# Retention ahead of the Fourier branch in a hybrid diffusion layer, with norm, contexts and gate moved into the heads

## The chip, the cores and the metric

The kernel runs on the eight cores of one Trainium2 chip, with no exchange between them. Each core takes two of the sixteen batches. The metric is device microseconds of the slowest core.

## The reference

One layer. From c and c_ctx adaLN gives shift, scale and gate. For each batch:

```python
h   = modulate(rms_norm(x, g_pre), shift, scale)         # x 2048 x 1024
h_c = modulate(rms_norm(ctx, g_pre), shift_c, scale_c)   # ctx 256 x 1024
f_in, f_gate, q, k, v, r_gate = split(h @ w_in)          # 6 x 512 columns
_, _, k_c, v_c, ... = split(h_c @ w_in)                  # final states of both directions: st_fwd, st_bwd
ret = bidirectional_retention(rotary(q), rotary(k), v, decay, st_fwd, st_bwd)   # 4 heads of 128, chunks of 128
ret = group_norm(ret) * gn_gain * silu(r_gate)
fou = (real(fft2(f_in, over the tokens and each group of 128 channels)) @ w_fourier) * silu(f_gate)
y   = concat(fou, ret) @ w_out
out = x + gate * rms_norm(y, g_post)
```

## The kernel before, in words

Each engine has a program of its own (sp_program, pool_program, pe_program, act_program, dve_program); they meet at semaphores only (Queue.wait_ge, line 129), and each engine runs its instructions in the written order. PSUM has eight banks of 512 f32 columns. A bank's next user waits for the event that frees it (Banks, line 139); banks 2 and 3 are handed out in turn by a ring (Ring, line 151), by TensorE and the readers alike.

Order of the work for batch 0: **norm** of x, sixteen tiles of 128 tokens in four groups (PE lines 508 to 524, ACT 839 to 891, DVE 1096 to 1136): ACT squares with a sum, Sqrt, VectorE reciprocal, half of the scalings on each, eight transposes a tile (line 520), and eight evictions a group that apply scale and shift and write hT (channels on partitions). The adaLN matmuls (line 531) come behind group 0 and need all of w_ada. Then **fourier(0)**: sixteen products of stride 16 over tokens (fproj, line 545: eight matmuls of 512 columns), evicted by VectorE as U (line 1153), a first-stage matmul each (st1, line 551), evicted by ACT as X, and shuffled to other partitions by an SP DMA of 128 KB (line 389); between them sixteen gate projections (fgate, line 558). Then E and S2 (lines 562 to 577), the second stage, and G (lines 579 to 587), the channel products, which VectorE multiplies into the silu of the gate. Then **context(0), context(1)** (norm of 256 tokens, k and v of all heads at line 619, states S0 at 629) and **gate** (line 640, a row replicated over 128 partitions). Then **retention(0)** and **out(0)**.

Retention goes by retention_order (line 776): heads n = 0 to 3, each of 20 slots. Slots 0 to 15 hold a projection P (line 649, eight matmuls of 384 columns, banks 0 and 1 in turn, evicted by ACT), slots 16 to 19 the gates RG (line 656, eight of 512). Around them two tables place the rest. EARLY belongs to the same head: R (rotary, four VectorE steps), X (eight transposes, line 666; ACT evicts, and makes the decayed copies KFB), QD, KV (line 676, chunk products), ST (state steps on VectorE, line 1074 from line 1238, one after another, each cast by GpSimd at line 485), SC (scores, line 685), PT (VectorE). LATE belongs to the head before: the rest of KV, ST, SC and PT in slots 0 to 6, O (lines 695 to 697) in slots 4 to 8, BN (statistics, line 1251), T in slot 10 (mean and variance, with rsqrt at line 1082 as a chain of VectorE steps), N (ACT) in slots 12 to 15, OTp (transposes, line 705) and OT. In n = 4 only LATE of head 3 is left, the drain, with RG of head 3 in slots 0, 2, 4 and 6.

**out(b)** (out_order, line 798): per tile of 128 tokens 16 matmuls (line 718). In batch 0 the norm of batch 1 runs beside it, and the result is added to a copy of x in DRAM by accumulating DMAs of GpSimd (line 495). w_out is loaded over the weights of heads 0 and 1, which are then loaded again for batch 1. In batch 1 x is loaded again (line 424), added on VectorE, and stored by SP.

Weights come on the GpSimd queue: constants, w_ada, the Fourier columns of w_in, then (line 454) the heads behind the last tile of x, and the gate's w_ada. SP loads x, in a ring of eight tiles.

Of the kernel before, what the change touches and what calls it, by code (L numbers as in the profile page):

```python
# [6 lines left out]
F32 = mybir.dt.float32  # L7
# [16 lines left out]
def host_consts():  # L24
# [7 lines left out]
    jj, sn, k = row // 32, row // 16 % 2, row % 16  # L32
# [129 lines left out]
class Mem:  # L162


    def __init__(self, nc, st):
        def din(name, shape):
# [17 lines left out]
        self.gg_scr = nc.dram_tensor("gg_scr", [NB, 128, D], F32).ap()  # L184
# [23 lines left out]
        o_identf = take(512)  # L208
# [14 lines left out]
        self.eps = v32(take(4), 1)  # L223
        P0 = self.P0 = self.off
# [19 lines left out]
        self.identf = v32(o_identf, 128)  # L244
# [28 lines left out]
        self.WADG = v16(o_BIG + 49152, 8 * 1024).rearrange("p (k c) -> p k c", k=8)
        self.bg_rep = v32(P0 + 24576, 1024)
        self.gp_rep = v32(P0 + 28672, 1024)
        self.ggt = v32(P0 + 32768, 1024)
        self.srep = v16(P0 + 36864, 2048).rearrange("p (k b m) -> p k b m", k=8, b=2)

        self.off = P0
        self.U = [v16(take(1024), 512) for _ in range(2)]  # L280
        self.X = [v16(take(1024), 512) for _ in range(4)]
        self.Xs = v16(take(16384), 8192).rearrange("p (k c) -> p k c", k=16)
        self.Yt = [v16(take(2 * 16 * 66 * 2), 2 * 16 * 66).rearrange("p (s q j) -> p s q j", s=2, q=16)
                   for _ in range(4)]
        assert self.off <= TOT
# [47 lines left out]
    def norm_bufs(self, base, n_xt):  # L333
        self.off = base
        b = {"xt": [self.v32(self.take(4096), 1024) for _ in range(n_xt)]}
        b["xn"] = [self.v16(self.take(2048), 1024) for _ in range(2)]
        b["junk"] = [self.v16(self.take(2048), 1024) for _ in range(2)] if n_xt == 8 else b["xn"]
        b["ssq"] = [self.v32(self.take(16), 4) for _ in range(2)]
        b["sd"] = [self.v32(self.take(16), 4) for _ in range(2)]
        b["rs"] = [self.v32(self.take(16), 4) for _ in range(2)]  # L340
        assert self.off <= TOT
        return b

# [7 lines left out]
def n_groups(key):  # L351

    return (4, 4) if key[0] == "x" else (1, 2)


def hT_bank(key, g):
    return 0 if key[0] == "c" else 4 * (g % 2)
# [4 lines left out]
def sp_program(q, s, M):  # L362
    dma = q.e.dma_start

    def norm_loads(key, src):
        n_g, nt = n_groups(key)
        bufs = M.norm[key]
        ring = len(bufs["xt"]) // nt
        for g in range(n_g):
            for t in range(nt):  # L370
                slot = nt * (g % ring) + t
                if g >= ring:
                    q.wait_ge(("xn%d" % (t % 2), key, g - ring, t))
                elif key[0] == "c":
                    q.wait_ge(("xT", "x0", 3, 3))
                    if key == "c1":
                        q.wait_ge(("xn%d" % (t % 2), "c0", g, t))
                dma(out=bufs["xt"][slot], in_=src[(g * nt + t) * 128:(g * nt + t + 1) * 128, :]).then_inc(
                    s.up("x%d" % slot, key, g, t, by=16), 16)
# [5 lines left out]
    def shuffles(b):  # L385

        for r in range(16):
            q.wait_ge(("X", b, r))
            dma(out=M.Xs[8 * r:8 * r + 8, :, :], in_=M.X[r % 4]).then_inc(s.up("shuf%d" % (r % 4), b, r, by=16), 16)
# [19 lines left out]
    for t in range(NT):  # L409
# [7 lines left out]
        if t == 3:  # L417
            load_GG(0)
# [998 lines left out]
```

## Time and profile before

| | |
|---|---|
| median of 3 runs | 865.99 us (865.4 to 866.61) |
| profiled execution | 865.92 us |
| its span, slowest core (4) | 864.4 us (cores 854.2 to 864.4) |
| PE busy | 640.8 us, 74% |
| DVE, ACT busy | 427.5 us (49%), 395.7 us (46%) |
| POOL busy | 109.4 us (13%) |
| mean granted TensorE clock, core 4 | 0.927 |
| DMA moved | 81.54 MB |
| ACT table loads | 10 |
| a tile of x | 512 KB; w_ada 8 x 512 KB as bf16, one head of w_in 1024 KB |

PE is TensorE, DVE VectorE, ACT ScalarE, POOL GpSimd. Busy shares are means over stages that have different limits, so the stages are to be read one by one, with what ends the idle time in each.

### The profile page before, as it was taken

To read this page: it belongs to the slowest core of one execution; us is meant where nothing else is said; L and a number is where in the kernel's file an instruction comes from. 1 tells how busy PE (TensorE), PEld (TensorE's weight loads), DVE (VectorE), ACT (ScalarE), POOL (GpSimd) and SP (SyncE) were. 2 spreads that over 40 slices of the span, in tenths; PEclk is the share of its full clock that TensorE was granted. 3 is DMA by queue.
4 is the path that set the end of the run, shared out by engine and by line. 5 is a ranking of instruction groups with operands and counts; after the bars stand their busy time and mean duration, and the time that the engine had idled before them with its cause. 6 is when DMAs were issued, how large, how long until landed. Compare 5 with 4: busy or idle time off the path is not lost.

```text
span 864.4 us, 14024 instructions; the slowest of 8 cores (854.2 to 864.4 us)
## 1 busy us (share of the span) xinstructions
PE 640.8 (74%) x4380; PEld 380.3 (44%) x4416; DVE 427.5 (49%) x1029; ACT 395.7 (46%) x752; POOL 109.4 (13%) x308
## 2 busy tenths in 40 slices
PE   0213699956979788885488878999897878754994
PEld 0113355455536455453244435555464645432442
DVE  1102321322446767576636652115577676755476
ACT  2628433633343635444367733354535463632432
POOL 4001200000012131211101130000121312120000
PEclk9999999977989898987889999999998989876998
DMA  8997992030798005020039989200000140006393
GB/s 156 223 219 177 183 187 56 13 99 1 146 146 148 1 1 98 2 74 24 1 125 206 206 135 156 58 20 0 2 1 1 19 82 1 2 2 219 128 310 147
DMA packets 31881, 81.54 MB, mean 94 GB/s; under 512 B 3776, under 2 KB 14656, under 8 KB 31680
## 3 DMA queue, kind: packets, MB, share of 16 engines
q1 hardware_dynamic: 16448, 51.75, 22.1%
q0 software_dynamic: 15360, 28.88, 21.3%
q8 instruction: 38, 0.62, 0.3%
q14 instruction: 35, 0.29, 0.1%
HBM read 79.09 MB, written 26.21 MB: 122 GB/s over the span
## 4 chain that ended last, share of the span: by engine, by line
PE 54%; DVE 15%; ACT 11%; issue 9%; DMA 6%; another core or an unknown queue 3%; DVEq 1%; SPq 1%; ACTq 0%; POOL 0%; POOLq 0%
PE ps L649 14%; ACT R L837 11%; PE ps L718 10%; DVE R L1066 6%; PE ps L558 6%; PE ps L545 5%; DVE R L1074 4%; DMA R<-x 4%; PE ps L656 4%; PE ps L619 2%; DVE R L1071 2%; PE ps L676 2%; PE ps L520 1%; DMA R<-R 1%
## 5 line engine op out<-in xcount | busy, mean ns | idle before, releaser
L837 ACT ACTIVATE R<-ps 128x512 bf16<-128x512 f32 (+7 forms) x344 | 207.7, 632 | 388.5 <-PE ps L649 119.8
L649 PE MATMUL ps<-R 128*128 128x384 bf16 x1024 | 192.3, 340 | 0.0
L1066 DVE TENSOR_TENSOR R<-R 128x16 f32<-128x16 f32 (+5 forms) x286 | 125.9, 469 | 71.3 <-ACT R L837 49.8
L649 PEld LDWEIGHTS ps<-R 128*128 128x128 bf16 x1024 | 100.4, 102 | 62.3 <-issue 10.2
L718 PE MATMUL ps<-R 128*128 128x512 bf16 x498 | 115.2, 386 | 3.3 <-DVE R L1074 2.2
L837 ACT ACTIVATE R<-R 128x512 bf16<-128x512 bf16 (+6 forms) x162 | 105.0, 688 | 19.2 <-DMA R<-x 10.0
L485 POOL CAST R<-R 128x128 bf16<-128x128 f32 x240 | 70.3, 293 | 297.0 <-DVE R L1074 297.0
L1074 DVE SCALAR_TENSOR_TENSOR R<-R,ps 128x128 f32<-128x128 f32 x240 | 83.2, 347 | 48.4 <-DVE R L1074 27.0
L1066 DVE TENSOR_TENSOR R<-ps,R 128x512 bf16<-128x512 f32 (+1 forms) x76 | 49.6, 685 | 64.4 <-PE ps L586 29.2
L837 ACT ACTIVATE R<-ps,R 128x128 bf16<-128x128 f32 (+2 forms) x152 | 62.5, 511 | 35.7 <-DVE R L1074 29.3
L718 PEld LDWEIGHTS ps<-R 128*128 128x128 bf16 x512 | 50.1, 99 | 61.5 <-issue 6.9
L545 PE MATMUL ps<-R 128*128 128x512 bf16 x250 | 63.8, 399 | 7.9 <-DVE R L1071 4.1
L656 PE MATMUL ps<-R 128*128 128x512 bf16 x246 | 62.9, 406 | 0.9 <-issue 0.4
L1153 DVE CAST R<-ps 128x512 bf16<-128x512 f32 x32 | 22.1, 691 | 82.0 <-PE ps L545 78.6
L558 PE MATMUL ps<-R 128*128 128x512 bf16 x251 | 58.9, 379 | 0.6 <-ACT R L837 0.3
L1074 DVE SCALAR_TENSOR_TENSOR R<-ps,R 128x512 bf16<-128x512 bf16 (+1 forms) x48 | 44.4, 925 | 15.0 <-PE ps L705 13.8
L545 PEld LDWEIGHTS ps<-R 128*128 128x128 bf16 x256 | 37.1, 146 | 30.8 <-issue 13.1
L676 PE MATMUL ps<-R 128*128 128x128 bf16 x240 | 26.1, 233 | 29.9 <-ACT R L837 20.7
L520 PE MATMUL ps<-R 128*128 128x128 bf16 x160 | 18.6, 309 | 39.8 <-ACT R L837 39.8
L666 PE MATMUL ps<-R 128*128 128x128 bf16 x256 | 22.8, 241 | 21.6 <-DVE R L1066 21.6
L558 PEld LDWEIGHTS ps<-R 128*128 128x128 bf16 x256 | 25.0, 98 | 30.7 <-issue 0.8
L1070 DVE TENSOR_SCALAR R<-R 128x1024 bf16<-128x1024 f32 (+4 forms) x44 | 22.8, 541 | 30.6 <-ACT R L837 17.5
(72 smaller groups left out, 552.6 us busy)
## 6 DMA issues: line engine op xcount, KB each, us to landing
R<-x SPq DMA_DIRECT2D x48, 512.0 KB, 7.8
out<-R POOLq DMA_DIRECT2D x16, 512.0 KB, 8.4
out<-R SPq DMA_DIRECT2D x16, 512.0 KB, 3.3
R<-w_in POOLq DMA_DIRECT2D x6, 1024.0 KB, 21.8
R<-w_ada POOLq DMA_DIRECT2D x8, 512.0 KB, 35.8
R<-R SPq DMA_DIRECT2D x32, 128.0 KB
R<-w_out POOLq DMA_DIRECT2D x2, 2048.0 KB, 16.1
R<-w_in POOLq DMA_DIRECT2D x1, 2048.0 KB, 67.7
```

The lines of the kernel that those rows point to most:

```text
L485: e.tensor_copy(out=M.S[:, sd, to, :], in_=M.st[sd][c % 2]).then_inc(s.up("cast%d" % sd, b, h, to), 1)
L520: ins = e.transpose(out=psb[bo + ic // 2][:, (ic % 2) * 512 + t * 128:(ic % 2) * 512 + (t + 1) * 128], in_=xn[:, ic * 128:(ic + 1) * 128], ...
L545: ins = e.matmul(ps[r % 2][:, :], M.hT[:, ic, r:2048:16], W(ic, 0, 512), start=ic == 0, stop=ic == 7)
L558: ins = e.matmul(ps[pg][:, :], W(ic, 512 + g * 128, 512 + (g + 1) * 128), M.hT[:, ic, tg * 512:(tg + 1) * 512], start=ic == 0, stop=ic == 7)
L649: ins = e.matmul(ps[t % 2][:, 0:384], M.hT[:, ic, t * 128:(t + 1) * 128], W(ic, 1024 + h * 512, 1408 + h * 512), start=ic == 0, stop=ic == 7)
L656: ins = e.matmul(ps[tg % 2][:, :], W(ic, 1408 + h * 512, 1536 + h * 512), M.hT[:, ic, tg * 512:(tg + 1) * 512], start=ic == 0, stop=ic == 7)
L666: ins = e.transpose(out=psb[k][:, (a * 4 + c) * 128:(a * 4 + c + 1) * 128], in_=M.qkv[h % 2][:, 4 * p + c, a * 128:(a + 1) * 128], identit ...
L676: ins = e.matmul(ps[k][:, c % 4 * 128:(c % 4 + 1) * 128], M.qkv[h % 2][:, c, sd * 128:(sd + 1) * 128], M.qkv[h % 2][:, c, 256:384], start= ...
L718: ins = e.matmul(ps[k + half], M.mixT[:, kc, t * 128:(t + 1) * 128], M.WOUT[:, kc, half * 512:(half + 1) * 512], start=kc == 0, stop=kc == 7)
L837: return e.activation(out=out, in_=in_, func=func, **kw)
L1066: return e.tensor_tensor(out=out, in0=in0, in1=in1, op=op)
L1074: return e.scalar_tensor_tensor(out=out, in0=in0, scalar=sc, in1=in1, op0=op0, op1=op1)
```

## The change

Each batch takes retention first and the Fourier branch behind it. Batch 0 starts with the norm of two groups of x only; the other twelve tiles (two groups of x, with the contexts of both batches as group 3 between them) are normed in slots 0 to 11 of head 0. All scalings go to VectorE. Context projections, states, the fold AB and the gate get slots in the heads. RG of head 3 moves into head 3. The drain of head 3 holds F(0) to F(16): the Fourier products and their first stage. The variance's inverse root is taken by ACT's Sqrt and a reciprocal. w_ada goes ahead of the constants, x tiles from the ninth on wait for it, each head's weights are issued as needed, w_out takes the place of heads 2 and 3. The core of the diff:

```diff
 def retention_order(b, **parts):
+FIRST = {8: [("CP",), ("CK",), ("CV",)], 9: [("S0",)]}
+CONTEXT = {16: [("CP",)], 17: [("CK",)], 18: [("CV",)], 19: [("S0",)]}
+NORM = {0: (8,), 1: (9,), 2: (10,), ..., 11: (19,)}
+    def turn(u):
+        do("XT", u)
+        if u == 3:
+            do("ADA")
+        if u % 4 == 3:
+            do("EV", u // 4)
+    def norm(u):
+        if u >= 2 and u not in (8, 9, 16, 17):
+            turn(u - 2)
+        do("SQ", u)
+        if u % 2:
+            do("RS", u // 2)
+            do("SCL", u - 1)
+            do("SCL", u)
+        if u in (7, 15, 19):
+            turn(u - 1)
+            turn(u)
+    if b == 0:
+        for u in range(8):
+            norm(u)
     for n in range(5):
         for i in range(20):
             if n < 4 and i < 16:
                 do("P", n, i)
-            elif n < 3 and i >= 16:
+            elif n < 4:
                 do("RG", n, i - 16)
-            elif n == 4 and i % 2 == 0 and i < 8:
-                do("RG", 3, i // 2)
+            elif i <= 16:
+                do("F", i)
             if n:
                 for part in LATE.get(i, ()):
                     do(part[0], n - 1, *part[1:])
             if n < 4:
                 for part in EARLY.get(i, ()):
                     do(part[0], n, *part[1:])
+            if b == 0 and n < 3:
+                for part in CONTEXT.get(i, ()):
+                    do(part[0], n + 1)
+            if b == 0 and n == 0:
+                for part in FIRST.get(i, ()):
+                    do(part[0], 0)
+                for u in NORM.get(i, ()):
+                    norm(u)
+            if b == 0 and (n, i) == (1, 3):
+                do("AB")
+            if b == 0 and (n, i) == (2, 3):
+                do("GT")

+def fourier_order(**parts):
+    for k in range(4):
+        do("fgate", k)
+    do("E")
+    do("S2", 0)
+    for g in range(4):
+        if g < 3:
+            do("S2", g + 1)
+        for n in range(4):
+            if g < 3:
+                do("fgate", 4 * g + 4 + n)
+            do("G", g, n)
```

```diff
 # TensorE
+        def F(r):
+            if r == 0:
+                q.wait_ge(("winf",), ("r1",))
+            if r < 16:
+                q.wait_ge(bank.take(r % 2, "U", b, r))
+                for ic in range(8):
+                    ins = e.matmul(ps[r % 2][:, :], M.hT[:, ic, r:2048:16], W(ic, 0, 512), ...)
+                ins.then_inc(s.up("fproj", b, r), 1)
+            if r:
+                q.wait_ge(("U", b, r - 1))
+                k = ring.next()
+                q.wait_ge(bank.take(k, "X", b, r - 1))
+                e.matmul(ps[k][:, :], M.R1[:, r - 1, :], M.U[(r - 1) % 2], ...)
+        def CP(h):      # 2 batches x 2 tiles x 8 matmuls of 256 columns, banks 6 and 7
+        def S0(h):      # 16 matmuls of 128 columns, bank 5
+        def GT():       # 2 x 8 matmuls of 512 columns, two output rows
 # VectorE
+        def F(r):
+            if r < 16:
+                q.wait_ge(("fproj", b, r), ("st1", b, r - 2) if r >= 2 else None)
+                ts(M.U[r % 2], ps[r % 2][:, :], 1.0, None, ALU.mult).then_inc(s.up("U", b, r), 1)
+            if r:
+                ring.next()
 def T(h):
-            chain(stt(var, tA, 0.25, tB, ALU.mult, ALU.add))
+            stt(var, tA, 0.25, tB, ALU.mult, ALU.add).then_inc(s.up("var", b, h), 1)
             ts(m, m, 0.5, None, ALU.mult)
-            chain(rsqrt(M.rvar, rs, M.rtA, M.rtB))
+            q.wait_ge(("var", b, h), ("gsd", b, h))
+            chain(e.reciprocal(out=rs, in_=M.rtA[0]))
             stt(nb, m, -1.0, rs, ALU.mult, ALU.mult).then_inc(s.up("nb", b, h), 1)
 # ScalarE
+        def T(h):
+            q.wait_ge(("var", b, h))
+            act(M.rtA[0], M.rvar[0], ACTF.Sqrt).then_inc(s.up("gsd", b, h), 1)
+        def F(r):
+            if r:
+                q.wait_ge(("st1", b, r - 1))
+                if r > 4:
+                    q.wait_ge(("shuf%d" % ((r - 1) % 4), b, r - 5))
+                act(M.X[(r - 1) % 4], ps[ring.next()][:, :], ACTF.Copy).then_inc(s.up("X", b, r - 1), 1)
 # GpSimd, behind the casts of ST(h, sd, p)
+    def loads(b, h, sd, p):
+        if b == 0 and (h, sd, p) == (0, 0, 1):
+            load_head(0, 1)
+            q.wait_ge(("xn0", 15))
+            dma(out=M.WADG, in_=wada_v[:, :, 2048:3072]).then_inc(s.up("wadg", by=16), 16)
+            load_head(0, 2)
+        if b == 0 and (h, sd, p) == (1, 0, 0):
+            load_head(0, 3)
+            dma(out=M.R1, ...)
+        if b == 0 and (h, sd, p) == (2, 0, 0):
+            q.wait_ge(("ggp", 1))
+            dma(out=M.WINF, in_=win_v[:, :, 0:1024]).then_inc(s.up("winf", by=16), 16)
+        if (h, sd, p) == (3, 1, 3):
+            q.wait_ge(("rgate", b, 3, 3))
+            dma(out=M.WOUT, ...)
 # SP
+    for u in range(20):
+        if u == 8:
+            q.wait_ge(("wada7",))
+        if u >= 8:
+            q.wait_ge(("xn0", u - 8))
+        dma(out=M.xa[u % 8], in_=src).then_inc(s.up("xa%d" % (u % 8), u, by=16), 16)
...
+    def shuffle(b, r):
+        if r == 0:
+            q.wait_ge(("score", b, 3, 3), ("QD", b, 3, 3))
+        q.wait_ge(("X", b, r))
+        dma(out=M.Xs[0][8 * r:8 * r + 8, :, :], in_=M.X[r % 4][0:64, :])
+        dma(out=M.Xs[1][8 * r:8 * r + 8, :, :], in_=M.X[r % 4][64:128, :])
+    for r in range(12):
+        shuffle(0, r)
+    for t in range(3):
+        load_xb(t)
+    for r in range(12, 16):
+        shuffle(0, r)
```

The memory map follows: the norm's tiles of batch 0 lie where mixT and the Fourier weights come later, and the output ring has eight tiles instead of seven.

## Rows read from the trace of the kernel before

**Rows 1.** Windows: length; busy PE, PEld, DVE, ACT, POOL (count); PEclk; DMA share; GB/s.

```profile
0.00:98.50 98.50, 19.48 (x264) 17.49 (x266) 18.34 (x47) 50.10 (x94) 17.65 (x32) 1.00 0.95 189
98.50:159.50 61.00, 60.74 (x266) 32.58 (x271) 11.06 (x16) 19.68 (x32) 0.00 (x0) 1.00 0.67 125
159.50:172.40 12.90, 11.84 (x101) 6.58 (x99) 8.01 (x14) 11.29 (x26) 0.00 (x0) 1.00 0.01 1
172.40:221.50 49.10, 32.20 (x353) 27.42 (x354) 15.44 (x30) 14.64 (x25) 0.53 (x2) 0.79 0.16 51
221.50:260.50 39.00, 34.02 (x213) 19.15 (x213) 18.00 (x37) 17.45 (x30) 3.46 (x12) 0.91 0.91 153
260.50:403.80 143.30, 113.41 (x875) 71.82 (x876) 98.28 (x288) 70.55 (x141) 28.84 (x97) 0.91 0.25 53
403.80:436.40 32.60, 16.57 (x123) 9.64 (x125) 17.85 (x63) 13.50 (x28) 5.28 (x18) 0.76 0.02 7
436.40:513.00 76.60, 63.53 (x374) 31.66 (x381) 44.97 (x79) 51.56 (x93) 11.88 (x14) 0.99 0.86 179
513.00:589.50 76.50, 72.50 (x368) 39.23 (x374) 21.71 (x32) 28.46 (x53) 3.53 (x4) 0.98 0.45 73
589.50:622.60 33.10, 30.89 (x208) 18.05 (x210) 16.84 (x36) 15.88 (x28) 4.05 (x14) 1.00 0.01 1
622.60:765.60 143.00, 113.47 (x879) 72.06 (x880) 98.36 (x288) 70.75 (x141) 28.88 (x97) 0.91 0.09 16
765.60:796.50 30.90, 15.58 (x121) 9.26 (x122) 17.86 (x63) 10.32 (x23) 5.28 (x18) 0.78 0.39 137
796.50:864.40 67.90, 56.61 (x250) 25.31 (x256) 40.76 (x40) 21.48 (x41) 0.00 (x0) 0.93 0.55 194
```

**Rows 2.** Timeline of TensorE: start, us, line, count, idle before and its releaser.

```profile
59.49 3.55 PE L531 MATMUL ps<-R 128*128 128x3 bf16 x128 [21.82 <-DMA R<-w_ada]
...
68.10 1.86 PE L520 MATMUL ps<-R 128*128 128x128 bf16 x16 [5.05 <-ACT R L837]
...
90.69 1.86 PE L520 MATMUL ps<-R 128*128 128x128 bf16 x16 [6.39 <-ACT R L837]
...
589.47 11.86 PE L649 MATMUL ps<-R 128*128 128x384 bf16 x72
```

**Rows 3.** The page's DMA queues: packets, MB, share of the 16 engines.

```profile
q1 hardware_dynamic: 16448, 51.75, 22.1%
q0 software_dynamic: 15360, 28.88, 21.3%
```

**Rows 4.** Timeline of VectorE in head 1 of batch 0, and one row of ScalarE.

```profile
281.26 0.17 DVE L1074 SCALAR_TENSOR_TENSOR R<-R 128x16 f32<-128x16 f32 x1
...
281.90 0.86 ACT L837 ACTIVATE R<-ps 128x384 bf16<-128x384 f32 x2
...
285.55 0.18 DVE L1074 SCALAR_TENSOR_TENSOR R<-R 128x16 f32<-128x16 f32 x1
...
304.16 0.34 DVE L1074 SCALAR_TENSOR_TENSOR R<-R,ps 128x128 f32<-128x128 f32 x1
...
305.71 0.35 DVE L1074 SCALAR_TENSOR_TENSOR R<-R,ps 128x128 f32<-128x128 f32 x1 [0.17 <-DVE R L1074]
```

**Rows 5.** Groups of instructions by form: busy us, mean ns, idle before.

```profile
L1153 DVE CAST R<-ps 128x512 bf16<-128x512 f32 x32 | 22.1, 691 | 82.0 <-PE ps L545 78.6 <-PE ps L551 3.3
...
L837 ACT ACT_TABLE_LOAD x10 | 12.8, 1283 | 16.3 <-DMA R<-c_qn 15.8
```

**Rows 6.** Timeline of TensorE behind a long and a short gap.

```profile
288.96 1.01 PE L666 MATMUL ps<-R 128*128 128x128 bf16 x8 [3.68 <-DVE R L1066]
289.77 2.77 PE L649 MATMUL ps<-R 128*128 128x384 bf16 x8
...
409.63 0.33 PE L676 MATMUL ps<-R 128*128 128x128 bf16 x3 [1.89 <-DVE R L1074]
409.80 1.89 PE L656 MATMUL ps<-R 128*128 128x512 bf16 x8
```

More of the change, by code:

```diff
@@ L223, in __init__ @@
         self.eps = v32(take(4), 1)
+        self.ssq, self.sd, self.rs, self.oss, self.osd, self.ors = [[v32(take(8), 2) for _ in range(2)]
+                                                                    for _ in range(6)]
         P0 = self.P0 = self.off
@@ L331, in small @@
         return self.v32(o, n), self.vi(o, n)
[L333 to L342, printed above, removed]
     def W(self, ic, c0, c1):
@@ L348, in W @@
         return self.WINR[h][:, ic, c0 - 1024 - 512 * h:c1 - 1024 - 512 * h]
[L351 to L357, printed above, removed]
+GROUP_OF_X = [0, 1, 2, 4]
+CTX_GROUP = 3
 def sp_program(q, s, M):
     dma = q.e.dma_start
[L365 to L379, printed above, removed]
-    for out, in_ in ((M.identf, M.cd["c_ident"]), (M.pn, M.cd["c_pn"]), (M.idx, M.cd["c_idx"]),
-                     (M.dl, M.dl_d.partition_broadcast(128)), (M.cT, M.cT_d), (M.bT, M.bT_d),
@@ L383, in sp_program @@
+    for out, in_ in ((M.cT, M.cT_d), (M.pn, M.cd["c_pn"]), (M.idx, M.cd["c_idx"]),
+                     (M.dl, M.dl_d.partition_broadcast(128)), (M.bT, M.bT_d),
                      (M.gpre, M.gpre_d), (M.gn, M.gn_d), (M.qn, M.cd["c_qn"])):
         dma(out=out, in_=in_).then_inc(s.up("small", s.total.get("small", 0), by=16), 16)
[L385 to L389, printed above, removed]
@@ new lines, in sp_program @@
+    for r in range(12):
+        shuffle(0, r)
+    for t in range(3):
+        load_xb(t)
+    for r in range(12, 16):
+        shuffle(0, r)
+    load_GG(0)
+    for t in range(3, NT):
+        load_xb(t)
+    def load_xr(t):
+        if t < 4:
+            q.wait_ge(("rgate", 1, 1, 3))
+        elif t < 7:
+            q.wait_ge(("out", 1, 3, 0))
+        else:
+            q.wait_ge(("yx", t - 7))
+        dma(out=M.xr[t % 7], in_=M.x[1, t * 128:(t + 1) * 128, :]).then_inc(s.up("xr%d" % (t % 7), t, by=16), 16)
@@ L428, in sp_program @@
+    for t in range(4):
+        load_xr(t)
+    for r in range(12):
+        shuffle(1, r)
+    for t in range(4, 7):
+        load_xr(t)
+    for r in range(12, 16):
+        shuffle(1, r)
     load_GG(1)
@@ L1339, in dve_program @@
         ts(M.DT[:, h, :], M.tmpD[h], QK_SCALE, None, ALU.mult).then_inc(s.up("DT", h), 1)
-    norm("x0", hook=ada)
     for b in range(NB):
+        retention(b)
         fourier(b)
-        if b == 0:
-            for bb in range(NB):
-                context(bb)
-            gate()
-        retention(b)
         out(b)
```

728 lines of the change are left out of this document (282 added, 446 removed).

## The prediction, made before the result was known

> **What bounds the kernel now.** I read the stages first. The windows by stage [rows 1] cut the span of 864.4 us at the points where TensorE turns to other work: first norm to 98.5, Fourier branch of batch 0 to 172.4, contexts and gate to 221.5, head 0 to 260.5, heads 1 to 3 to 403.8, drain of head 3 to 436.4, output to 513.0, and then batch 1 the same way. The reader is to see where PE's busy time falls short of the stretch: 19 of 98.5 us in the first norm, 32 of 49.1 in the contexts, 16.6 of 32.6 and 15.6 of 30.9 in the drains. In the Fourier products it is full. So the start waits for DMA and for ScalarE, the drains wait on dependences, and the rest is near TensorE's pace, with some 30 us lost over six full heads (143.3 - 113.4, and 143.0 - 113.5).
>
> The timeline of TensorE [rows 2] says what the start waits for: the adaLN matmuls (L531) stand until 59.49 for w_ada; then one group of four tiles takes 11.3 us ((90.69 - 68.10) / 2), released by ACT each time, since ACT does squares, half of the scalings and half of the evictions.
>
> **The start.** The page's queues [rows 3] give what a byte costs the 16 engines: software 0.213 x 864.4 / 28.88 = 6.4 us a MB, hardware 0.221 x 864.4 / 51.75 = 3.7 us a MB. Up to 59.49 they carry 12 tiles of x (6.3 MB, 23 us), w_ada (4.2 MB, 27 us) and 1.1 MB of constants (7 us): 57 us, full from about 2.5. The change puts the constants behind w_ada and holds tiles 9 and later until w_ada is in. What stays is 8 tiles (15.5) and w_ada (27): w_ada lands at about 46, 13 us sooner. Before, the second group of tiles was transposed some 12 us after w_ada (59.49 to 72, estimate from 68.10 and the 11.3 us group). The same path gives a first projection P(0,0) at 58 where the first Fourier product stood at 98.5: **-40.5**.
>
> **Head 0 of batch 0.** It had 39.0 us after contexts and gate of 49.1 (88.1 together). Now it holds twelve norm tiles, the context and state of head 0, and the context projection of head 1. Bounds: if the norm hides in the head, ACT sets the end: three groups at about 9 us (11.3 less the scalings that go to VectorE), 17.5 of the head itself [rows 1], some 4 of contexts, 48. If nothing overlaps: 3 x 11.3 + 39 + 9 = 82. In-order queues tie them: P(i) waits for the eviction of P(i-2), which ACT does behind a square, and P(4g) for the eviction of group g. Also w_in of head 1 is issued only behind ST(0,0,1), slot 14, and CP(1) reads it in slot 16; 1 MB is 6.7 us of the engines, so some 5 us of stall. I take **67**, nearer the serial end: -21.
>
> **Contexts and gate in heads 1 and 2.** The work that a head takes over is TensorE's CP (32 matmuls of 256 columns, 3.5 us) and S0 (1 us), four VectorE products and three ACT evictions, in slots 16 to 19, where the engines were already waiting for each other: 5 us a head. The fold AB in head 1 adds 1, the gate in head 2 3.5 of PE and four 512-wide VectorE steps (2.8) in a slot full of state steps: 4. In all +6 and +9 over 48: **+15**. If they hid fully it would be +7, at most +22. RG(3), four groups of eight matmuls that move from the drain into head 3, costs 0.6: in both batches the three heads took the same 143 us with the third lacking it, so its slots have room for most of the 6.9 us.
>
> **The variance.** The chain of sixteen small VectorE steps, 281.26 to 285.73 [rows 4], is cut behind its first: ACT takes a Sqrt and VectorE one reciprocal. ACT is busy with two evictions to 282.76, then loads a table (1,283 ns, [rows 5]), 0.3 for the root, 0.5 for reciprocal and product: done near 284.9. **-0.85** for each of six heads, -2 in each drain, where ACT is free. The load back to Silu falls in slot 16; the eviction it delays is needed two slots later, so nothing. There will be some 13 more loads. The Trainium skill (ScalarE: Activation LUTs, What ACT_TABLE_LOAD costs) puts a switch at 2.66 us, a drain of 1.38 counted in, and asks to batch by set. By that each head would lose 0.5 where I have it win 0.85, and the sum would be some 11 us higher; the row here is of the load alone.
>
> **The last head's drain.** This is the part that the change counts on, and I give it little. The drain had 32.6 and 30.9 us; the sixteen Fourier products with their sixteen first-stage matmuls need 16 x 1.95 = 31.2 (17 slots of 8 matmuls at 0.216 and one more; 61.0 us [rows 1] holds 32 such groups and 16 singles). Side by side they would take 37 to 40. But F(i) stands ahead of the drain's parts on every queue. VectorE must evict U(i) (0.69, [rows 5]) before the state steps of the slot, and can do that only when product i has ended; the state steps run at 0.52 each (304.16 to 305.71, [rows 4]), four to a slot; and TensorE, in order, stands before the next KV or SC until they free bank 2 or 3. With st1 taking every other turn of that ring of two banks, the old alternation is gone: KV(1,2) waits for ST(0,3) of its own slot. So in slots 1, 2, 3, 5 and 6 product, eviction and steps run one after another: 1.73 + 0.9 + 2.0 and no overlap, some 2.8 us of idle TensorE each, 14 us. Add 2.5 for PT in slots 1 and 4, 1 for the first KV, 2 at the variance, 2.5 in slots 13 to 16 where ACT has X and N. 31.2 + 5.3 (92 small matmuls) + 22 = 58.5, and **59** with some lower clock. Bounds: 38 and 75.
>
> Clock: after 3.68 us of idling eight 384-wide matmuls took 2.77 us, twice what they take in a full run (11.86 / 72 x 8 = 1.3); after 1.89 us eight 512-wide ones kept 1.89, the upper level of 2.4 GHz [rows 2, 6]. The new gaps of 2 to 3 us lie between, hence the upper bound (16 us a stage).
>
> **The rest of the Fourier branch** now has 16 gates (27.7), E, S2 and 32 products of 512 (7), in one stream with four gates as cover for the last shuffle: 41. Stage sums for one batch: before 61.0 + 12.9 + 32.6 = 106.5, after 59 + 41 + 0.6: **-6**; batch 1: 76.5 + 30.9 = 107.4, **-7**, since P(0) no longer waits for the last group of hT as the first product did at 513. Work moved past queues: the shuffles become 32 issues of half the size, the x loads 0 to 2 now stand in the middle of them on SP (2 us each); four gates cover both. Output stages are untouched: 76 and 68.
>
> **Sum:** 58 + 67 + 53.5 + 56 + 47 + 59 + 41 + 76 = 457.5; batch 1: 33 + 141 + 59 + 41 + 68 = 342. 799.5 of span; the profiled execution had 865.92 against its span of 864.4, and the median is 865.99, so **801**.
>
> **Rivals.**
> - The drain is hidden as meant. For: VectorE has 17.9 us of work in the old drain and 11 more now, less than the products' 31. Against: the order on its queue, above. 40 a stage in place of 59: 801 - 38 = **763**.
> - Head 0 does not run beside the norm and the weights of head 1 come late, or the clock falls in each gap of the drain: up to +14 and +16 a stage: **830**.
> - Slower than before: TensorE stays at the lower level through the drain's products and the gates behind them, because products of 1.73 alternate with gaps of 2.5. Price 31.2 + 27.7 a batch, 118 in all: **919**; against the forecast's gain of 65 us it decides when over half of these matmuls run at 1.2 GHz. For: the drains show 0.76 and 0.78 granted [rows 1]. Against: that clock fell at 3.7 and 9 us gaps, and the gates are dense.
> - The change does not do what it says: the first head waits for all of the norm. Then the start is -40 + 33 and head 0 is 48: 801 + 14, inside the second rival.
>
> **How the numbers follow.** The forecast (780 to 820) 0.56, the hidden drain 0.22, the slow second rival 0.16, slower than before 0.04, no change 0.02. The range leaves out the last two and little of the first two: 766 to 832. A measurement here tells 0.2%, 1.7 us. Faster 0.94, same 0.02, slower 0.04.
>
> **What would show it.** L531 ends near 46 and the first P at 58; head 0 ends near 125; in the drain stage TensorE has gaps of 2 to 3 us that end with DVE state steps, five to a batch, and VectorE idles while each product runs. The prediction is wrong if the drain stage takes under 45 us, if head 0 takes under 55, or if the granted clock is under 0.8 in the gates.

## The result, and where the time went

The changed kernel takes 834.16 us (median of 4 runs) where the one before took 865.69 beside it: ratio 0.963, 95% interval 0.959 to 0.968. The forecast was 801, range 766 to 832. So the direction was right and the size was not: a gain of 32 us where 65 were forecast, the time of the second rival (830), just above the range. Some runs, of the kernel before too, have half of the cores at a lower clock and take longer (904.38 us is one of the four here), so the ratios, and the times below, are of the other runs, whose median for the changed kernel is 832.9 us. The profiled execution took 832.57 us with a span of 830.9; the other seven cores had 821.6 to 830.5.

The windows of the changed kernel by the forecast's stages, which answer to [rows 1] (length; busy PE, PEld, DVE, ACT, POOL; PEclk; DMA share; GB/s):

```profile
0.00:63.10 63.10, 10.60 (x192) 10.09 (x193) 12.99 (x35) 21.78 (x49) 8.91 (x19) 1.00 0.99 201
63.10:118.60 55.50, 34.95 (x247) 23.44 (x244) 24.32 (x51) 33.67 (x64) 1.70 (x6) 0.80 0.29 82
118.60:152.00 33.40, 22.78 (x144) 13.83 (x145) 10.62 (x24) 10.54 (x18) 5.00 (x11) 0.77 0.66 92
...
303.00:366.90 63.90, 44.62 (x238) 24.87 (x235) 25.79 (x66) 19.02 (x38) 6.16 (x19) 0.89 0.45 88
366.90:409.00 42.10, 40.62 (x222) 19.46 (x222) 8.13 (x12) 19.84 (x38) 0.00 (x0) 0.93 0.12 30
...
658.10:722.80 64.70, 45.69 (x239) 26.15 (x236) 25.78 (x66) 19.16 (x38) 6.16 (x19) 0.87 0.42 87
722.80:763.00 40.20, 37.98 (x223) 18.70 (x224) 8.47 (x13) 19.34 (x37) 0.00 (x0) 1.00 0.13 20
```

All stages beside the forecast's terms; the differences add up to the 31.4 us by which the span is off:

| stage | forecast | measured | off |
|---|---|---|---|
| batch 0: start to P(0,0) | 58 | 63.1 | +5.1 |
| head 0, slots 0 to 11 and 12 to 19 | 67 | 55.5 + 33.4 | +21.9 |
| heads 1, 2, 3 | 53.5, 56, 47 | 51.1, 53.8, 46.1 | -5.5 |
| drain with Fourier products | 59 | 63.9 | +4.9 |
| rest of Fourier, output | 41, 76 | 42.1, 74.9 | 0 |
| batch 1: heads 0 to 3 | 33 + 141 | 33.8 + 140.4 | +0.2 |
| drain with Fourier products | 59 | 64.7 | +5.7 |
| rest of Fourier, output | 41, 68 | 40.2, 67.9 | -0.9 |

Two thirds of it is one stage. Its timeline on TensorE (start, us, line, count, idle before and its releaser; L566 transposes the norm's tiles, L636 is P, L576 the context projection):

```profile
70.78 0.61 PE L566 MATMUL ps<-R 128*128 128x128 bf16 x8 [2.40 <-DVE R L1066]
...
76.10 0.61 PE L566 MATMUL ps<-R 128*128 128x128 bf16 x8 [1.66 <-DVE R L1066]
...
84.08 1.01 PE L566 MATMUL ps<-R 128*128 128x128 bf16 x8 [4.33 <-DVE R L1066]
...
118.70 2.72 PE L636 MATMUL ps<-R 128*128 128x384 bf16 x8 [3.24 <-ACT R L877]
...
140.55 5.33 PE L576 MATMUL ps<-R 128*128 128x256 bf16 x32 [9.06 <-DMA R<-w_in]
```

The last row is the wait for head 1's weights: 9.06 us, then 32 matmuls at the lower level in 5.33 us (3.66 in e1_w1, below). Up to 118.6 the reader is to see a repeating wait for the norm's scalings (DVE L1066): TensorE transposes two tiles, does two P, and waits. A pair of tiles takes 5.3 us (70.78 to 76.10) although TensorE has 3.65 us of work in it (70.78 to the end of the second P), and ScalarE, at 33.67 of 55.5 us, isn't full either. The other pairs take up to 8.0 us, with a group's evictions or the lower clock in them, and one stretch with head 0's context projection 15.7. Nothing is full; a chain is being followed. Scaling waits for reciprocal, that for the root, that for the squares, and ScalarE comes to the squares only after P's evictions, which stand ahead of them:

```profile
69.21 0.30 ACT L877 ACTIVATE R<-R 128x2 f32<-128x2 f32 x1
69.42 0.47 ACT L877 ACTIVATE R<-ps 128x384 bf16<-128x384 f32 x1
69.79 1.04 ACT L877 ACTIVATE R<-R 128x1024 bf16<-128x1024 f32 x1
...
72.79 0.49 ACT L877 ACTIVATE R<-ps 128x384 bf16<-128x384 f32 x1 [1.87 <-PE ps L636]
73.17 1.05 ACT L877 ACTIVATE R<-R 128x1024 bf16<-128x1024 f32 x1
...
74.46 0.29 ACT L877 ACTIVATE R<-R 128x2 f32<-128x2 f32 x1
```

From root to root (69.21, 74.46) it is 5.25 us, and 1.87 of them ScalarE stands for a P that TensorE can do only behind the scalings that follow the root at 69.21.

The drain, on VectorE and then on TensorE (L620 is the Fourier product, L626 the first stage, L1070 the state step, L1066 at 512 columns the eviction of U):

```profile
315.31 0.69 DVE L1066 TENSOR_SCALAR R<-ps 128x512 bf16<-128x512 f32 x1 [3.92 <-PE ps L620]
315.92 0.34 DVE L1070 SCALAR_TENSOR_TENSOR R<-R,ps 128x128 f32<-128x128 f32 x1
```

```profile
310.94 0.38 PE L626 MATMUL ps<-R 128*128 128x512 bf16 x1 [2.69 <-DVE R L1070]
...
311.81 3.32 PE L620 MATMUL ps<-R 128*128 128x512 bf16 x8
...
317.44 0.38 PE L663 MATMUL ps<-R 128*128 128x128 bf16 x4 [2.10 <-DVE R L1070]
317.66 3.20 PE L620 MATMUL ps<-R 128*128 128x512 bf16 x8
...
335.65 3.35 PE L620 MATMUL ps<-R 128*128 128x512 bf16 x8
...
339.05 1.89 PE L620 MATMUL ps<-R 128*128 128x512 bf16 x8
```

The two views are one ring, as forecast: VectorE stands 3.92 us for the product, evicts it, does the state steps, and TensorE stands 2.1 to 2.8 us for these, four times (2.69, 2.10, 2.76 and 2.62). A fifth gap, of 1.19, ends with VectorE's step on the scores (PT) and not with a state step. Behind the four the product takes 3.32, 3.20, 2.98 and 3.35 us in place of 1.90, the lower level: 5.3 us.

### The profile page after: what moved, and what is told of

It is laid out like the page before. It is cut to its first block, busy times and chain, and to the rows that moved or that the text cites. A ratio compares the mean times of both kernels' runs of the same rounds, so it can differ in the third digit from the quotient of the medians.

```text
span 830.9 us, 13668 instructions; the slowest of 8 cores (821.6 to 830.9 us)
## 1 busy us (share of the span) xinstructions
PE 635.9 (77%) x4272; PEld 364.6 (44%) x4272; DVE 413.4 (50%) x937; ACT 401.9 (48%) x767; POOL 106.1 (13%) x301
## 3 DMA queue, kind: packets, MB, share of 16 engines
q0 software_dynamic: 15248, 28.88, 23.1%
## 4 chain that ended last, share of the span: by engine, by line
PE 53%; ACT 14%; DVE 14%; issue 11%; DMA 6%; SPq 1%; DVEq 1%; ACTq 0%; POOL 0%; POOLq 0%
ACT R L877 13%; PE ps L636 12%; PE ps L706 10%; PE ps L522 7%; PE ps L620 6%; DVE R L1070 5%; DVE R L1062 5%; DMA R<-x 4%; PE ps L643 3%; PE ps L576 2%; DVE R L1066 2%; PE ps L663 2%; PE ps L566 2%; DMA R<-w_in 1%; DVE R L1067 1%
## 5 line engine op out<-in xcount | busy, mean ns | idle before, releaser
L877 ACT ACTIVATE R<-ps 128x384 bf16<-128x384 f32 (+6 forms) x348 | 207.6, 625 | 357.6 <-PE ps L636 108.5
L636 PE MATMUL ps<-R 128*128 128x384 bf16 x1024 | 196.0, 342 | 4.6 <-ACT R L877 4.5
L1062 DVE TENSOR_TENSOR R<-R 128x1024 bf16<-128x1024 bf16 (+4 forms) x212 | 111.8, 566 | 53.4 <-ACT R L877 45.0
L636 PEld LDWEIGHTS ps<-R 128*128 128x128 bf16 x1024 | 100.4, 102 | 67.2 <-issue 17.2
L706 PE MATMUL ps<-R 128*128 128x512 bf16 x512 | 113.3, 379 | 0.0
L1070 DVE SCALAR_TENSOR_TENSOR R<-R,ps 128x128 f32<-128x128 f32 x240 | 83.1, 346 | 44.6 <-DVE R L1070 27.1
L877 ACT ACTIVATE R<-R 128x512 bf16<-128x512 bf16 (+7 forms) x164 | 96.5, 625 | 8.4 <-DMA R<-x 4.0
L1062 DVE TENSOR_TENSOR R<-ps,R 128x512 bf16<-128x512 f32 (+2 forms) x82 | 50.7, 634 | 94.3 <-PE ps L551 66.9
L706 PEld LDWEIGHTS ps<-R 128*128 128x128 bf16 x512 | 49.3, 98 | 57.4 <-issue 0.9
L620 PE MATMUL ps<-R 128*128 128x512 bf16 x256 | 71.0, 428 | 0.0
L566 PE MATMUL ps<-R 128*128 128x128 bf16 x160 | 17.3, 286 | 68.8 <-DVE R L1066 68.8
L877 ACT ACTIVATE R<-ps,R 128x128 bf16<-128x128 f32 (+1 forms) x148 | 62.0, 507 | 16.0 <-PE ps L566 9.9
L522 PE MATMUL ps<-R 128*128 128x512 bf16 x256 | 62.5, 392 | 2.4 <-DVE R L1070 2.0
L643 PE MATMUL ps<-R 128*128 128x512 bf16 x256 | 59.2, 379 | 0.0
L1066 DVE TENSOR_SCALAR R<-ps 128x512 bf16<-128x512 f32 x32 | 21.9, 689 | 67.7 <-PE ps L620 67.7
L663 PE MATMUL ps<-R 128*128 128x128 bf16 x240 | 25.0, 226 | 37.5 <-ACT R L877 20.9
L877 ACT ACT_TABLE_LOAD x23 | 29.5, 1283 | 38.3 <-DMA R<-c_qn 27.0
L1070 DVE SCALAR_TENSOR_TENSOR R<-ps,R 128x512 bf16<-128x512 bf16 (+1 forms) x48 | 44.3, 924 | 5.6 <-PE ps L692 4.1
L566 PEld LDWEIGHTS ps<-R 128*128 128x128 bf16 x160 | 14.8, 131 | 71.7 <-issue 71.4
L620 PEld LDWEIGHTS ps<-R 128*128 128x128 bf16 x256 | 36.3, 149 | 22.7 <-issue 9.9
L1066 DVE TENSOR_SCALAR R<-R 128x1024 bf16<-128x1024 f32 (+4 forms) x54 | 29.4, 578 | 32.5 <-ACT R L877 30.3
```

The source lines that it names most:

```text
L522: ins = e.matmul(ps[pg][:, :], W(ic, 512 + g * 128, 512 + (g + 1) * 128), M.hT[:, ic, tg * 512:(tg + 1) * 512], start=ic == 0, stop=ic == 7)
L566: ins = e.transpose(out=psb[4 + ic // 2][:, ic % 2 * 512 + t * 128:ic % 2 * 512 + t * 128 + 128], in_=M.xn0[u % 2][:, ic * 128:(ic + 1) * ...
L620: ins = e.matmul(ps[r % 2][:, :], M.hT[:, ic, r:2048:16], W(ic, 0, 512), start=ic == 0, stop=ic == 7)
L636: ins = e.matmul(ps[t % 2][:, 0:384], M.hT[:, ic, t * 128:(t + 1) * 128], W(ic, 1024 + h * 512, 1408 + h * 512), start=ic == 0, stop=ic == 7)
L643: ins = e.matmul(ps[tg % 2][:, :], W(ic, 1408 + h * 512, 1536 + h * 512), M.hT[:, ic, tg * 512:(tg + 1) * 512], start=ic == 0, stop=ic == 7)
L663: ins = e.matmul(ps[k][:, c % 4 * 128:(c % 4 + 1) * 128], M.qkv[h % 2][:, c, sd * 128:(sd + 1) * 128], M.qkv[h % 2][:, c, 256:384], start= ...
```

## The experiments

Theory A, in four parts: head 0 lost some 11 us to late weights; slots 0 to 11 follow a chain of latency through three in-order queues; the drains follow a ring closed by the place of U's eviction; the start waits for adaLN matmuls behind late tiles. The rivals: the engines' work or the DMA engines set these stages, and moving one instruction changes little. Ratios are to the kernel before.

**e1_w1, head 1's weights at the start.**

```diff
+    load_head(0, 1)     (behind the constants)
...
         if b == 0 and (h, sd, p) == (0, 0, 1):
-            load_head(0, 1)
```

> The weights of head 1 are issued at the start, behind the constants, in place of behind the state steps of slot 14. Theory A (head 0 lost more than forecast because of this late load): the gap of 9.1 us before the context projection of head 1 goes, and the matmuls behind it keep the upper clock; stage 118.6 to 152 falls from 33.4 to about 22, the whole from 832 to about 821. Theory B (the load only hides a wait that another engine ends a moment later, or takes bandwidth from the tiles of the norm): 828 or more, with the gap filled by another releaser or the norm's part of head 0 longer by some us.

0.950 (0.945 to 0.955), span 817.6. TensorE in the changed stretch:

```profile
129.41 0.39 PE L671 MATMUL ps<-R 128*128 128x128 bf16 x4
129.63 3.66 PE L575 MATMUL ps<-R 128*128 128x256 bf16 x32
```

The wait is gone, not moved: head 0 takes 78.1 us (61.29 to 139.42) in place of 88.9. The weights were late by where their load was issued, and the megabyte more at the start held up nothing there (the first P came at 61.29).

**e2_fu, U evicted behind the drain's parts of its slot on VectorE.** The place in the list of slots is all that changes:

```diff
+            if n == 4 and i < 16:
+                do("FU", i)        (behind the LATE parts)
...
+        def FU(r):                 (the two lines taken out of F below)
...
         def F(r):
-            if r < 16:
-                q.wait_ge(("fproj", b, r), ("st1", b, r - 2) if r >= 2 else None)
-                ts(M.U[r % 2], ps[r % 2][:, :], 1.0, None, ALU.mult)...
             if r:
                 ring.next()
```

> On VectorE alone, the eviction of a Fourier product goes behind the drain's parts of its slot; TensorE's and ScalarE's order is unchanged. Theory A (the drain stage is long because the eviction stands ahead of the state steps): the gaps in front of L626, L663 and L672 in slots 1 to 6 fall from 2.1-2.8 us to about 1, each drain stage from 64 to 50-54, the whole by 20 to 28, to about 806. Theory B (the two banks of the ring or the first-stage matmuls tie it, whatever VectorE's order): each stage within 3 us of 64 and the whole above 826.

0.932 (0.928 to 0.936), span 803.0, the largest effect of a single edit. Its TensorE:

```profile
309.54 1.90 PE L620 MATMUL ps<-R 128*128 128x512 bf16 x8
...
312.44 0.38 PE L672 MATMUL ps<-R 128*128 128x128 bf16 x4 [0.79 <-DVE R L1072]
...
324.23 0.59 PE L626 MATMUL ps<-R 128*128 128x512 bf16 x1 [4.03 <-ACT R L879]
```

Up to 320 product, first stage and state product now follow each other with gaps under 1 us, and every product keeps 1.90: the drains take 52.4 and 49.6 us in place of 63.9 and 64.7. The state steps of the slot are done while the product runs, instead of behind its end. Two gaps stay. That of 4.03 us waits for an eviction on ScalarE, which stands 8.01 us for the first shuffle: SP issues it at 313.01, behind the last scores, and ScalarE goes on at 323.49, while w_out, issued at 307.10, is being loaded. The product behind this gap takes 3.62 us. The other, of 2.14 us at 340.34, waits for VectorE. Whether the shuffle's late issue or the load beside it makes the first was not tried.

**e3_serial, products behind the drain.**

```diff
-            elif i <= 16:
-                do("F", i)
...
+    for i in range(17):
+        do("F", i)
```

> The Fourier products no longer stand in the drain; the drain runs alone and F(0) to F(16) follow it. Theory A (side by side they gain next to nothing): the drain takes some 28, the products 33 more, the whole within 8 us of 832. Theory B (the drain hides most of the products, as the change means it to): 20 us or more a batch longer, 870 or above.

0.963 (0.959 to 0.966), 831.41 us: the same time as with the products in the drain. The ends of drain and products, and what comes behind:

```profile
328.04 2.34 PE L620 MATMUL ps<-R 128*128 128x512 bf16 x5
```

```profile
362.39 3.61 PE L522 MATMUL ps<-R 128*128 128x512 bf16 x16 [0.89 <-ACT R L877]
...
373.84 0.25 PE L531 MATMUL ps<-R 128*128 128x32 bf16 x4 [3.84 <-DMA R<-R]
```

Some 27 us of drain (301 to 328) and 34.4 of products (328.04 to 362.39) add up to 61, and a shuffle shows with 3.84 us. Side by side as the change has it, it was 63.9: the overlap that the change is named for gave nothing, until its eviction was moved (e2_fu).

**e4_normfirst, all twenty tiles normed ahead of head 0.**

```diff
-        for u in range(8):
+        for u in range(20):
             norm(u)
...
-                for u in NORM.get(i, ()):
-                    norm(u)
```

> All twenty tiles of the norm are done ahead of head 0, with no projection between. Theory A (beside the norm head 0 gains little): first projection at about 97, head 0 then takes some 50 with the wait for the weights of head 1, end of head 0 at 147 to 157 against 152.0, the whole within 8 us of 832. Theory B (the overlap is worth what it was meant to be, most of the head): end of head 0 at 170 or later, the whole at 850 or above.

0.960 (0.956 to 0.964), 828.0 us. The first P stands at 95.45 where it stood at 63.15, and head 0 ends at 150.53 where it ended at 152.0. So this overlap gave nothing either: what the slots of the head gain, the start loses. The twelve tiles alone take 33.3 us here (from 62.1, where the transposes of the first eight end, to 95.45), head 0 alone 55.1, with the same wait of 9.07 us for the weights of head 1.

**e5_ada, adaLN matmuls behind tile 1.**

```diff
-        if u == 3:
+        if u == 1:
             do("ADA")
```

> The adaLN matmuls stand behind the transposes of tile 1 in place of tile 3; nothing else is changed. In the changed kernel w_ada had landed by 41 (issued at 2.2 to 5.9, 35.0 us at most to landing), but the adaLN matmuls stood until 48.1 behind tile 3, which landed near 46. Theory A (the start ran 5 us over the forecast because tile 3 is late and the adaLN path queues behind it): shift and scale are ready at about 46 in place of 53, the first projection comes at 57 to 59 in place of 63, the whole 4 to 5 us shorter, about 828. Theory B (w_ada itself is late, or the second group's tiles set the first projection): the first projection above 61 and the whole within 2 us of 832.

0.957 (0.956 to 0.959), first P at 59.26 (63.15), head 0 ends at 148.82. The matmuls stood behind tile 3 in TensorE's queue; they start at 40.27, which was 48.06. It is worth 4 us. By ScalarE's rows of the changed kernel tile 3 was squared at 43.52, so it had landed sooner than the 46 of the expectation; what stood until 46.40 were its transposes, behind square, root and scaling.

**e6_tdve, the root back on VectorE.** The small steps come back, ScalarE's Sqrt and its two table loads a head go.

```diff
-            q.wait_ge(("var", b, h), ("gsd", b, h))
-            chain(e.reciprocal(out=rs, in_=M.rtA[0]))
+            chain(rsqrt(M.rvar, rs, M.rtA, M.rtB))
```

> The variance's inverse root goes back to the chain of VectorE steps; ScalarE takes no Sqrt in the heads and loads 13 tables fewer. Theory A (as forecast, 0.85 us for each of six heads and 2 for each drain): 6 to 12 us longer than the changed kernel, about 841, with the gaps ahead of the transposes of piece 1 back at 3.4 to 3.8 us and the lower clock behind each. Theory B (each switch of tables costs 2.66 us, so the change lost by it): 5 to 11 us shorter, about 824.

0.971 (0.968 to 0.973), 838.7 us, 6 more than the changed kernel; the intervals of the two ratios (0.959 to 0.968 there) only just part. The wait of head 1's piece 1, in the changed kernel and in this one:

```profile
181.19 0.70 PE L653 MATMUL ps<-R 128*128 128x128 bf16 x8 [2.94 <-DVE R L1062]
```

```profile
180.97 0.61 PE L653 MATMUL ps<-R 128*128 128x128 bf16 x8 [3.51 <-DVE R L1058]
```

This gap is 0.57 to 1.02 us longer in each of the six heads that have it, 4.4 us in all. In the two drains the gap at the variance is 3.36 us where it was 1.29 and 1.47. What that part of the change costs ScalarE stands in the groups of the page, and in its timeline in head 1, both of the changed kernel:

```profile
L877 ACT ACT_TABLE_LOAD x23 | 29.5, 1283 | 38.3 <-DMA R<-c_qn 27.0
```

```profile
174.87 0.86 ACT L877 ACTIVATE R<-ps 128x384 bf16<-128x384 f32 x2
175.75 1.28 ACT L877 ACT_TABLE_LOAD   x1
177.04 0.22 ACT L877 ACTIVATE R<-R 128x16 f32<-128x16 f32 x1
```

e6_tdve has 7 loads, so the root buys its 6 us with sixteen more of 1,283 ns each, 20.5 us of ScalarE in all, on an engine that has room at these points. The Trainium skill (ScalarE: Activation LUTs, What ACT_TABLE_LOAD costs) states 2.66 us a switch, the load and a drain of 1.38. The trace agrees on the load. No drain stands in it: the eviction before the load ends at 175.73 and the root begins at 177.04, 1.31 us in all. By the page's figure two switches, 5.3 us, would have cost a head more than the small steps did. The measurement decides, and the version with the loads is the faster.

**e8_xfirst, w_ada issued after x tile 3 has landed.**

```diff
+    q.wait_ge(("xa3", 3))
     for k in range(8):
         dma(out=M.WADA[:, k, :], in_=wada_v[:, k, 0:2048])...
```

> GpSimd issues w_ada only when tile 3 of x has landed. Theory A (what the engines carry up to shift and scale is one sum, and the order within it matters little): tile 3 by 15, w_ada from 13 to 42-46, first projection 58 to 62, the whole 0 to 5 us shorter than 832. Theory B (w_ada first is right, as its last part is what all wait for): first projection at 68 or later, the whole 5 us longer or more.

0.961 (0.958 to 0.963), 830.04 us. TensorE's first work in the changed kernel and here:

```profile
40.47 1.86 PE L566 MATMUL ps<-R 128*128 128x128 bf16 x16 [40.47 <-DVE R L1066]
46.40 1.86 PE L566 MATMUL ps<-R 128*128 128x128 bf16 x16 [4.07 <-DVE R L1066]
48.06 3.60 PE L513 MATMUL ps<-R 128*128 128x3 bf16 x128
```

```profile
21.76 1.86 PE L567 MATMUL ps<-R 128*128 128x128 bf16 x16 [21.76 <-DVE R L1067]
...
47.28 0.57 PE L514 MATMUL ps<-R 128*128 128x3 bf16 x16 [2.14 <-DMA R<-w_ada]
```

The first tiles are transposed 19 us sooner, and the adaLN product ends at 47.8, 4 us sooner than 51.66: it trades one wait for the other. The first P stands at 59.34. Of the 5 us that the start was over, either edit gets 4 back; the gain of this one in the whole time is not clear of the noise.

**c1_three, e1, e2 and e5 together.**

> Three of the edits together: weights of head 1 at the start, the eviction of the products behind the drain's parts on VectorE, the adaLN matmuls behind tile 1. Theory A (three separate places, the gains add): 12 + 28 + 4, about 789. Theory B (they share a wait, above all the start of head 0 and the load of head 1's weights, which then comes late again by the earlier start): 797 or more.

0.917 (0.915 to 0.918), 792.74 us, span 790.3. The three gains add for the most part (from a span of 830.9: 13 in e1_w1, 28 in e2_fu and 5 in e5_ada would give 785, 790.3 was measured), so the three waits lay on the path one after another. What the missing 5 us are was not traced.

**e9_skew, squares and roots two tiles ahead.** The next pair's reciprocal stands ahead of this pair's scalings.

```diff
-        do("SQ", u)
+        if u == 0:
+            do("SQ", 0)
+            do("SQ", 1)
+            do("RS", 0)
+        if u + 2 < 20:
+            do("SQ", u + 2)
         if u % 2:
-            do("RS", u // 2)
+            if u + 2 < 20:
+                do("RS", u // 2 + 1)
             do("SCL", u - 1)
...
         def RS(k):
-            q.wait_ge(("sd0", k))
+            q.wait_ge(("sd0", k), ("xn0", 2 * k - 3) if k >= 2 else None)
```

> The squares and the root of the norm run two tiles further ahead of their scalings; all else as in the changed kernel. Theory A (head 0's first twelve slots are a latency chain, from a tile's transposes over the next projection, its eviction, the square behind it, root, reciprocal and scaling back to transposes, 5.3 us for two slots and 7 to 8 where an eviction of a group stands in it): the gaps of 1.7 to 4.3 us ahead of the transposes shrink, slots 0 to 11 take 40 to 46 in place of 55.5, head 0 with its wait for weights some 10 shorter, the whole about 822. Theory B (ScalarE's load or the lower clock bounds these slots): 53 or more, the whole above 829.

A miss: 0.966 (0.963 to 0.968), 835.8 us, slots 0 to 11 54.3 us and the same period:

```profile
76.08 0.61 PE L566 MATMUL ps<-R 128*128 128x128 bf16 x8 [1.94 <-DVE R L1072]
...
81.29 0.61 PE L566 MATMUL ps<-R 128*128 128x128 bf16 x8 [1.56 <-DVE R L1072]
```

5.2 us, still released by the scalings. VectorE, in order, now waits for the next pair's root before it may scale this pair: the chain had kept its length with other names on it. The start lost by it as well: the first scalings now stand behind the root of tiles 2 and 3, the first transposes come at 46.40 (40.47) and the first P at 67.98 (63.15).

**c3_four and c4_five, this order on c1_three, without and with e8_xfirst.**

> The three edits of c1_three and the squares two tiles ahead. Theory A: 792.7 less the same 10, about 783. Theory B (no gain from the order of the squares): 791 or more.

> As c3_four, and w_ada issued when tile 3 of x has landed. With the squares ahead the order of the loads could matter more than alone (there 2 to 3 us): 0 to 4 us below c3_four if the first projection waits for tiles, the same or longer if it waits for w_ada.

0.922 (0.919 to 0.924) and 0.923 (0.920 to 0.926), 798.2 and 799.3 us: no gain on c1_three (0.917), rather some 5 us lost, as follows from e9_skew's start: the first P stands at 66.19 in c3_four and at 59.36 in c1_three. In c4_five it stands at 67.14, so on top of the others e8_xfirst gives nothing.

**e10_skew2, scalings ahead of the next reciprocal.** The squares and the wait in RS are as in e9_skew.

```diff
         if u % 2:
-            do("RS", u // 2)
             do("SCL", u - 1)
             do("SCL", u)
+            if u + 2 < 20:
+                do("RS", u // 2 + 1)
```

> As e9_skew, but the root and reciprocal of the next pair stand behind this pair's scalings. In e9_skew VectorE had the next pair's reciprocal ahead of the scalings, so each scaling still waited for a square of its own slot and the chain was as long as before (5.3 us for two slots, gaps of 1.6 to 4.2 us). Theory A (head 0's first twelve slots are that latency chain): the scalings no longer follow a root, the gaps ahead of the transposes fall under 1 us where no group's eviction stands in between, slots 0 to 11 take 40 to 46 in place of 55, the whole some 10 shorter, about 823. Theory B (ScalarE's load, with the lower clock, sets the pace whatever stands where): slots 0 to 11 take 52 or more, the whole above 829.

0.951 (0.949 to 0.953), span 820.9: 10 us from the order of squares, roots and scalings. TensorE:

```profile
66.07 0.61 PE L566 MATMUL ps<-R 128*128 128x128 bf16 x8
...
69.19 1.46 PE L636 MATMUL ps<-R 128*128 128x384 bf16 x8 [0.77 <-ACT R L883]
70.49 0.61 PE L566 MATMUL ps<-R 128*128 128x128 bf16 x8
...
103.56 1.87 PE L566 MATMUL ps<-R 128*128 128x128 bf16 x16 [4.47 <-DVE R L1072]
108.66 2.72 PE L636 MATMUL ps<-R 128*128 128x384 bf16 x8 [3.24 <-ACT R L883]
```

The pair takes 4.4 us (66.07 to 70.49), and the transposes no longer wait for VectorE there but P for ScalarE, 0.77 us. Slots 0 to 11 take 47.8 us (60.90 to 108.66) in place of 55.5, not the 40 to 46 of the theory; the other 2 us are in the start (first P at 60.90 where it was 63.15). At the last group of four tiles 4.47 and 3.24 us stay. VectorE's rows there show head 0's rotary steps (2.76 us from 98.24) and four state steps ahead of the last scalings at 102.66; the 3.24 us are the evictions of the group. Moving these was not tried.

**c5_four, c1_three with this order.**

> This order of squares and scalings with the three edits of c1_three. Theory A: 792.7 less 10, about 783. Theory B: 790 or more.

0.910 (0.907 to 0.912), 786.21 us: 48 us less than the changed kernel by the spans (782.9 and 830.9) and 79 or 80 less than the one before, the fastest here. On c1_three the order gives 6 to 7 us, between the two theories, where it gave 10 alone. Its windows, start, head 0, heads 1 to 3, drain, rest of Fourier:

```profile
0.00:59.60 59.60, 10.66 (x192) 10.11 (x193) 12.89 (x35) 23.41 (x52) 9.83 (x20) 1.00 0.97 198
59.60:130.20 70.60, 51.85 (x388) 33.82 (x389) 34.43 (x75) 42.64 (x80) 6.23 (x16) 0.90 0.54 112
130.20:281.40 151.20, 126.81 (x1010) 80.19 (x1014) 97.14 (x261) 84.89 (x168) 30.58 (x99) 0.98 0.59 93
281.40:332.80 51.40, 39.16 (x229) 24.10 (x232) 26.07 (x66) 18.84 (x38) 6.21 (x19) 0.96 0.54 108
332.80:373.00 40.20, 38.73 (x211) 18.87 (x216) 7.61 (x11) 18.86 (x36) 0.00 (x0) 0.93 0.17 35
```

Head 0 went from 88.9 to 70.6, the drain from 63.9 to 51.4; the rest of Fourier, which no edit touched, stands at about 40.

## Why the prediction was wrong, and where it was right

**The step that failed is head 0 of batch 0, taken at 67.** It measured 88.9, past its own upper bound of 82, in which the wait for the weights had no term at all. Two terms were mis-sized. The weights of head 1: "some 5 us of stall" was 9.06 of wait and 1.7 of the lower clock behind it; e1_w1 puts the whole at 10.8 in the stage (88.9 to 78.1), some 6 of the 21.9. The step had only the transfer's time in it (6.7 us); the load was issued at 128.68 and its data used at 140.55, 11.9 us, with two more loads (3 MB) issued within 2 us behind it. The other 16 are the norm beside the head: the sum took a value between "hidden" and "nothing overlaps", while the order of the queues let nothing overlap. e4_normfirst, which norms first, takes 88.4 us for both, one after the other, and e10_skew2 takes 7.7 us out of the twelve slots by order alone; what is left of them above TensorE's own work is not shown by any run. The text named "in-order queues tie them" and then priced that at a part of the serial case; following one pair of tiles around the three engines gives the 5.3 us a pair that the rows show. So the mechanism was named and mis-sized, and this one step is two thirds of the whole miss.

**The start**, 58 forecast and 63.1 measured, missed by its model. w_ada did come by 41, sooner than the 46 of the sum, but the adaLN product waited in TensorE's queue for tile 3, and x tiles came late beside w_ada. The sum had counted bytes and no order (e5_ada: 4 us).

**The drain** was forecast as a ring of product, eviction and state steps with five gaps of 2 to 3 us that end with state steps; there are four, of 2.10 to 2.76, and one of 1.19 behind another step, and e2_fu shows that the place of the eviction makes them. TensorE was idle 19.3 of 63.9 us where 22 was in the sum. Its busy time was 44.6 where it had 36.5, and 5.3 of that is four products at the lower level, for which the 59 held too little; the other 2.8 were not traced. Less idle time and more busy time partly cancel, which leaves +4.9 and, in batch 1, +5.7. "The drain is hidden as meant" (0.22) is ruled out for this order. e2_fu shows that the work can overlap in another order: there the stage is 11.5 and 15.1 us shorter.

**Heads 1 to 3** came 5.5 us under. The contexts and the gate cost less than the 15 us taken. What gave it back seems to be the clock, 0.96 to 0.97 in these heads (0.91 before, [rows 1]): TensorE was busy for 128.3 us, where the 113.4 of before and the forecast's own terms for the added work (two times 4.5, 1, 3.5 and 6.9) give 133.8, an estimate. No run tried it apart.

**The variance**: the path over ScalarE was as worked out, a little longer (from 174.23 to the end of the product behind the reciprocal, 178.25, 4.0 us where it was 4.5 and 3.6 were forecast), and e6_tdve puts the whole at 6 us of the 9 forecast (six heads at 0.85, two drains at 2). The count of loads, 13 more, holds: the root brings sixteen, the rest of the change takes three away.

**The rest of Fourier, the output stages and batch 1's heads** held within about 1 us each. The rival of 919 us, the lower clock in the gates, did not come: granted 0.93 and 1.00 there. The second rival, "head 0 does not run beside the norm and the weights come late, or the clock falls in the drain", is what happened: of its prices head 0's 14 was 21.9 and the drain's 16 was 5 a stage. Its time of 830 was near by luck, as one price was too low and the other too high; its chance of 0.16 was too low, and the range stopped just above it. The rival in which the first head waits for all of the norm is not what happened (the first P stood at 63.15), but e4_normfirst, which does just that, takes about the same time.

## What to carry to other kernels

When work is put beside other work on in-order queues, follow one period around all engines, with every eviction that stands ahead in each queue, before taking any credit for the overlap; where the waits closed a ring here, the overlap was worth nothing, and the busy shares didn't show it. Then look at order first: three edits that only moved instructions within a queue and one earlier load took 48 us off (c5_four), where the change itself had taken 32. A load's place is priced by issue to landing, and where the space was there it cost nothing to issue it early (e1_w1).

## What the runs showed that was not expected

Beside w_ada, on the software queue, what was issued at about the same time came late too. The small constants of the first activation and the x tiles of the start, ScalarE's rows in the changed kernel and in e8_xfirst, where w_ada waits:

```profile
27.02 1.28 ACT L877 ACT_TABLE_LOAD   x1 [27.02 <-DMA R<-c_qn]
...
43.52 1.06 ACT L877 ACTIVATE R<-R 128x1024 bf16<-128x1024 f32 x1 [1.22 <-DMA R<-x]
```

```profile
8.18 1.28 ACT L878 ACT_TABLE_LOAD   x1 [8.18 <-DMA R<-c_qn]
```

The same constants were there at 27.02 beside w_ada, at 8.18 without it, and at 15.77 in the kernel before; the fourth tile was squared at 43.52 where it had been at 28.88. Yet w_ada ended within some microseconds of the same time either way (by 41, and by 47.28 in e8_xfirst), so the start moved by 4 us only. And sixteen table loads more, on an engine that is busy for half of the span and in place of a VectorE chain on the path, made the kernel faster, by 6 us.
